# A different order around the gates, the keys and the attention output of a hybrid MLA and RWKV-7 encoder

## The chip, the cores and the metric

The kernel runs on one core of a Trainium2 chip. The metric is the device time of one execution in microseconds (us); three executions are given, and the median is taken. The core has engines that run their own instruction lists side by side and meet only at semaphores: TensorE (PE, matrix products), VectorE (DVE), ScalarE (ACT), GpSimd (POOL) and SyncE (SP, which issues the DMAs). Matrix products land in eight PSUM banks; everything else lies in SBUF. A bank or a tile can be written again only when its last reader is done, so reuse turns into waits between engines.

## The reference

One sequence of 256 positions and width 1024 goes through two layers. Each layer adds half a SwiGLU, then the mixing of two head groups, then half a second SwiGLU. In the mixing, the RMS-normalised input is projected once (`w_in`), and its columns are split:

```python
def layer(x):
    x = x + 0.5 * swiglu_1(rms(x))
    p = rms(x) @ w_in
    y_mla = mla(p[..., :416])          # 8 heads, rope, causal by chunks of 64
    y_rwkv = rwkv7(p[..., 416:])       # 8 heads of 64, per-step state update
    x = x + concat(rms(y_mla) * beta_a, rms(y_rwkv) * beta_r) @ w_out
    return x + 0.5 * swiglu_2(rms(x))

# inside rwkv7, for the heads' r, w, k, v and the gate a:
kk = k * k_k;  kk = kk / norm(kk)
k  = k * (1 + (a - 1) * k_a)
# per step: state = state*w + (state @ -kk)(kk*a)^T + v k^T ;  y = state @ r
y = groupnorm(y) * gain + bias + sum(r * k * r_k) * v;  y = y * g
```

## The kernel before, in words

Everything is float32. A product with a weight is made of three products of rounded parts: ACT writes the rounded part of a weight block (`whi`, L528), DVE writes the rest (`wlo`, L797), and PE multiplies high by high, low by high and high by low (L1330 to L1332). A weight block is 128 by 1024; raw blocks, `whi` and `wlo` each have a ring of three slots. In the program `ahead(i)` is the split of block `i` of the list `MIX_BLOCKS`, on ACT and on DVE alike; the DMA of a block waits for the DVE split three blocks earlier, and an ACT split waits until PE has used the block that held the slot.

A layer is SwiGLU (22 tiles, a loop), mixing, SwiGLU. The mixing is straight-line code, written by hand once for each engine; the tables `MIX_V`, `MIX_A` and `MIX_P` only name the steps of DVE, ACT and PE in their order, so that other engines can wait for a step by name. No planner or scheduler decides anything: the order of the instructions is the order of the code, and each engine runs its own list strictly in that order, so a waiting instruction holds up all behind it on its engine.

Four stretches of the mixing matter here.

**Keys and gates.** PE makes the projection tiles gp, wa, k0 to k3, r0 to r3, v0 to v3 and g0, one of 24 products each, with small work between them. For each tile DVE scales it (L960), does its next weight split (L797), and mixes it with the shifted copy that ACT makes (L967). After tile k3, PE multiplies the latent keys and values (`kvup`) into banks 4 to 7. ACT copies banks 4 and 5 out and DVE banks 6 and 7 (L655, L656, L1046, L1047; step `kv_e` on each), since the sums of squares of the keys (`kkss`, L1522) and the queries' product reuse the banks. `kf` (L683) is the factor 1 + (a - 1) k_a on ACT, `kk` (L1062) the normalised key, `kk2` (L1067) the key times 1 + a; `kmod` (L1087) is the key times `kf`.

**Chunk matrices.** DVE scales `kk` by the decays into `AR` and `bC` (`a_c`, L1077, and `b_c`, L1081). PE needs both for the first chunk products (`gb0`, `gb1`, L1343), which stand between tiles v0 and v1. Two transposing copies (`ti0`, `ti1`) stand behind tile g0 and wait for DVE's scaling of v3 and of g0, since they reuse those tiles' banks. Then come the triangular solves.

**The chunk loop.** Four rounds `c`: PE makes `x`, the attention scores of two heads (`sc`, L1464 and L1465, into banks 2 and 3), `u`, `s` and `y`; DVE copies `x` and `u` out, updates the state, and takes the maximum of the scores (`highest`, L975 to L982); ACT takes the exponentials (`exps`, L604). PE's next scores wait for ACT, which has to have read banks 2 and 3. `kept_y` (L1212) copies two rounds of `y` out; `bonus_half` (L1208) multiplies the bonus, which sits in bank 7.

**The tail.** PE transposes the probabilities (`turned_prob`, L1337 in six groups of four), takes the means of `y` (`mean`, L1715), multiplies the probabilities by the values (`attended`, L1706 to L1708, heads 0 to 3 and then 4 to 7), and the variances (`var`, L1721). ACT copies each group of transposes (`kept_prob`, L745) and squares the centred `y` (`gsq`, L757), which DVE centres (`yc`, L1241). The exponentials of the last two heads, `exps(3)`, stand between.

## Time and profile before

| quantity | value |
|---|---|
| median of three runs | 1216.21 us (1211.78 to 1216.26) |
| the profiled execution | 1216.21 us, of which its span 1214.4 us |
| PE busy | 1161.1 us (96%) |
| DVE busy | 800.0 us (66%) |
| ACT busy | 555.8 us (46%) |
| the chain that ended last | PE 81%, DVE 11%, ACT 5%, issue 2%, DMA 1% |
| PE's waits for DVE's scalings (L960), both layers | 5.7 us in 4 waits, the longest 2.1 us |
| mean granted TensorE clock, of full speed | 0.979 |

The profile is of one execution. Its times count from the start of the span; the mixing of the first layer lies at some 215 to 420 us. The chain is followed back from the last instruction, at each step to what released it. The granted clock is TensorE's, as a share of its 2.4 GHz; 0.5 is 1.2 GHz. A row's figure in square brackets is how long its engine stood idle just before it, and which instruction ended that wait.

### The profile page before, as it was taken

How to read it: one execution, taken by the hardware profiler on the slowest of the kernel's cores; microseconds unless marked ns; L12 is line 12 of the kernel's file. 1: busy time of each engine (PE TensorE's matmuls, PEld its weight loads, DVE VectorE, ACT ScalarE, POOL GpSimd, SP SyncE). 2: the span in 40 equal slices, each digit the busy share in tenths (PEclk: the TensorE clock that was granted, in tenths of full speed). 3: DMA queues.
4: the chain of work that ended last, by engine and by line, in shares of the span. 5: the costliest groups of instructions: out<-in, count | busy, mean ns of one | idle time of the engine just before them, and what ended most of it. 6: DMA issues, size and time to landing. Idle time of an engine off the chain costs nothing.

```text
span 1214.4 us, 27163 instructions
## 1 busy us (share of the span) xinstructions
PE 1161.1 (96%) x10708; PEld 1071.3 (88%) x10708; DVE 800.0 (66%) x1456; ACT 555.8 (46%) x959; POOL 1.7 (0%) x10
## 2 busy tenths in 40 slices
PE   7999999998988999999999999999989899999998
PEld 6999998997967799999989999989978688899997
DVE  4666667787633876666686666678775458666665
ACT  4444445674233444444454444456723234444443
POOL 0000000000000000000000000000000000000000
PEclk8999999999997999999999999999999979999999
DMA  6666666643000366666656666665520004666664
GB/s 181 192 189 184 181 187 176 166 123 104 5 2 1 105 174 189 180 184 189 182 147 191 179 187 189 184 169 154 135 66 4 2 18 139 183 182 188 187 181 133
DMA packets 243958, 173.41 MB, mean 143 GB/s; under 512 B 14428, under 2 KB 228596, under 8 KB 243892
## 3 DMA queue, kind: packets, MB, share of 16 engines
q1 hardware_dynamic: 243892, 172.46, 48.9%
q8 instruction: 50, 0.82, 0.3%
q14 instruction: 16, 0.13, 0.0%
HBM read 171.39 MB, written 1.05 MB: 142 GB/s over the span
## 4 chain that ended last, share of the span: by engine, by line
PE 81%; DVE 11%; ACT 5%; issue 2%; DMA 1%; SPq 0%; DVEq 0%; ACTq 0%
PE bank L1330 22%; PE bank L1331 22%; PE bank L1332 22%; PE bank L1343 8%; DVE wlo L797 2%; PE bank L1337 2%; ACT whi L528 2%; DVE xlo L826 1%; PE bank L1465 1%; PE bank L1367 1%; DMA raw<-in_ffn_w_gate_dram 1%; ACT work L636 0%; PE bank L1706 0%; PE bank L1464 0%; PE bank L1708 0%
## 5 line engine op out<-in xcount | busy, mean ns | idle before, releaser
L797 DVE TENSOR_TENSOR wlo<-raw,whi 128x1024 fp32r<-128x1024 f32 (+1 forms) x322 | 391.9, 1221 | 250.8 <-ACT whi L528 249.9
L1330 PE MATMUL bank<-xhi,whi 128*128 128x256 f32 x1696 | 484.3, 286 | 6.5 <-DVE xlo L826 5.7
L1331 PE MATMUL bank<-xlo,whi 128*128 128x256 f32 x1696 | 480.7, 283 | 0.0
L1332 PE MATMUL bank<-xhi,wlo 128*128 128x256 f32 x1696 | 480.5, 283 | 0.0
L528 ACT ACTIVATE whi<-raw 128x1024 fp32r<-128x1024 f32 (+1 forms) x322 | 338.2, 1052 | 292.3 <-PE bank L1332 267.6
L1330 PEld LDWEIGHTS bank<-xhi,whi 128*128 128x128 f32 x1696 | 325.8, 192 | 13.6 <-issue 8.2
L1331 PEld LDWEIGHTS bank<-xlo,whi 128*128 128x128 f32 x1696 | 326.0, 192 | 3.7 <-issue 0.5
L1332 PEld LDWEIGHTS bank<-xhi,wlo 128*128 128x128 f32 x1696 | 325.9, 192 | 0.0
L1330 PE MATMUL bank<-whi,hhi 128*128 128x512 f32 x352 | 138.7, 394 | 6.8 <-DVE hlo L915 6.8
L1331 PE MATMUL bank<-wlo,hhi 128*128 128x512 f32 x352 | 138.0, 392 | 0.0
L1332 PE MATMUL bank<-whi,hlo 128*128 128x512 f32 x352 | 137.0, 389 | 0.0
L566 ACT ACTIVATE work<-work 128x256 f32<-128x256 f32 x88 | 36.7, 418 | 160.7 <-DVE work L905 160.7
L1330 PEld LDWEIGHTS bank<-whi,hhi 128*128 128x128 f32 x352 | 66.4, 189 | 20.1 <-DVE wlo L797 8.7
L1332 PEld LDWEIGHTS bank<-whi,hlo 128*128 128x128 f32 x352 | 66.1, 188 | 14.5
L1331 PEld LDWEIGHTS bank<-wlo,hhi 128*128 128x128 f32 x352 | 66.4, 189 | 10.5
L1343 PE MATMUL bank<-work 64*64 64x64 f32 (+1 forms) x1728 | 61.8, 222 | 1.1 <-DVE work L1081 1.1
L1343 PEld LDWEIGHTS bank<-work 64*64 64x64 f32 x1728 | 57.4, 135 | 3.0 <-DVE work L1081 1.5
L907 DVE TENSOR_TENSOR work<-bank,R 128x256 f32<-128x256 f32 x88 | 36.7, 417 | 9.8 <-PE bank L1332 9.8
L572 ACT ACTIVATE hhi<-work 128x256 fp32r<-128x256 f32 x88 | 36.8, 418 | 10.0 <-DVE work L912 10.0
L912 DVE SCALAR_TENSOR_TENSOR work<-work 128x256 f32<-128x256 f32 x88 | 37.4, 425 | 3.6
L909 DVE TENSOR_TENSOR work<-work 128x256 f32<-128x256 f32 x88 | 37.4, 425 | 3.0
L915 DVE TENSOR_TENSOR hlo<-work,hhi 128x256 fp32r<-128x256 f32 x88 | 36.9, 419 | 0.0
(221 smaller groups left out, 1045.1 us busy)
## 6 DMA issues: line engine op xcount, KB each, us to landing
raw<-in_ffn_w_gate_dram SPq DMA_DIRECT2D x88, 512.0 KB, 3.9
raw<-in_ffn_w_up_dram SPq DMA_DIRECT2D x88, 512.0 KB, 3.9
raw<-in_ffn_w_down_dram SPq DMA_DIRECT2D x88, 512.0 KB, 3.5
raw<-in_w_in_dram SPq DMA_DIRECT2D x32, 512.0 KB, 3.8
raw<-in_w_out_dram SPq DMA_DIRECT2D x16, 512.0 KB, 3.5
raw<-in_w_q_up_dram SPq DMA_DIRECT2D x4, 384.0 KB, 3.3
xtok<-in_x_dram SPq DMA_DIRECT2D x4, 256.0 KB, 5.3
raw<-in_w_in_dram SPq DMA_DIRECT2D x4, 256.0 KB, 4.3
```

Of the source, the lines that this page charges most:

```text
L528: nc.scalar.activation(whi[:, b.slot, 0:width], raw[:, b.slot, 0:width], ACT.Copy).then_inc(hi_ready, 1)
L566: nc.scalar.activation(ft[:, parity, :], gs[:, parity, :], ACT.Tanh, scale=0.5).then_inc(tanh_done, 1)
L572: nc.scalar.activation(hhi[:, parity, :], ft[:, 2 + parity, :], ACT.Copy).then_inc(hhi_done, 1)
L797: V_.tensor_tensor(wlo[:, b.slot, 0:width], raw[:, b.slot, 0:width], whi[:, b.slot, 0:width].bitcast(F32), ALU.subtract).then_inc(lo_ready, 1)
L907: V_.tensor_tensor(h, u[:, 0:SEQ], R[:], ALU.mult).then_inc(h_steps, 1)
L909: V_.tensor_tensor(h, h, gs[:, parity, :], ALU.mult).then_inc(h_steps, 1)
L912: V_.scalar_tensor_tensor(h, t, 1.0, h, ALU.add, ALU.mult).then_inc(h_steps, 1)
L915: V_.tensor_tensor(hlo[:, parity, :], h, hhi[:, parity, :].bitcast(F32), ALU.subtract).then_inc(hlo_done, 1)
L1330: mm(out, hi, mhi, start=start, stop=False, **kw)
L1331: mm(out, hi, mlo, start=False, stop=False, **kw)
L1332: return mm(out, lo, mhi, start=False, stop=stop, **kw)
L1343: ins = mm(out[half], lhs[half], rhs[half], start=start, stop=stop, **kw)
```

## The change

It has five parts, all in the mixing, so each is executed twice, once in each layer.

1. ACT copies all four banks of keys and values out (eight copies), DVE none; PE no longer waits for DVE there.
2. ACT computes `kf` right behind `lw`, ahead of `kksq` and of those copies, in place of behind tile r3.
3. On DVE the tile r2 goes ahead of `kk` and `kk2`; `kmod` goes right behind `kk2`, and tile r3 with its split ahead of `a_c` and `b_c`. `kk2` is written over `ta` rather than `lc`.
4. In the chunk loop, `kept_y(0)` and `bonus_half(0)` go ahead of `highest` in rounds 1 and 2.
5. In the tail, `mean` goes ahead of the third group of transposes; on ACT `gsq` goes ahead of the third copy and of `exps(3)`; `attended` writes banks 2 and 3 in place of 0 and 1 and so waits for `exps(3)`, and `var` goes to bank 0.

The core of the diff (of the step tables one line; the others follow the code in the same way):

```diff
-         + ["x0", "u0", "s0"] + max_steps(0) + ["x1", "u1", "sa1", "s1"] + max_steps(1)
-         + ["ye0", "x2", "u2", "sa2", "s2"] + max_steps(2) + ["bonus0", "x3", "u3", "ye1", "bonus1"] + max_steps(3)
+         + ["x0", "u0", "s0"] + max_steps(0) + ["x1", "u1", "sa1", "s1", "ye0"] + max_steps(1)
+         + ["x2", "u2", "sa2", "s2", "bonus0"] + max_steps(2) + ["x3", "u3", "ye1", "bonus1"] + max_steps(3)
...
+                act.wait_ge(mix_act.sem, mix_act.at(l, "ta"))
+                for j in range(4):
+                    ins = nc.scalar.activation(kf[:, SEQ * j:SEQ * (j + 1)], ta[:, SEQ * j:SEQ * (j + 1)], ACT.Identity,
+                                               bias=half[:, 8 + j:9 + j], scale=half[:, 12 + j:13 + j])
+                ins.then_inc(mix_act.sem, mix_act.step("kf"))
                 act.wait_ge(mix_dve.sem, mix_dve.at(l, "sh_k3"))
                 for j in range(4):
                     ins = nc.scalar.activation(sc[:, SEQ * j:SEQ * (j + 1)], kT[:, SEQ * j:SEQ * (j + 1)], ACT.Square,
@@ -648,7 +653,7 @@
                 ins.then_inc(mix_act.sem, mix_act.step("kksq"))
                 ahead(12)
                 act.wait_ge(w_used, mixed(l, "kvup"))
-                for j in range(2):
...
-                act.wait_ge(mix_dve.sem, mix_dve.at(l, "kv_e"))
                 squares("ksq", 1, H, 2 * H, True)
...
-                act.wait_ge(mix_act.sem, mix_act.at(l, "ta"))
-                for j in range(4):
-                    ins = nc.scalar.activation(kf[:, SEQ * j:SEQ * (j + 1)], ta[:, SEQ * j:SEQ * (j + 1)], ACT.Identity,
-                                               bias=half[:, 8 + j:9 + j], scale=half[:, 12 + j:13 + j])
-                ins.then_inc(mix_act.sem, mix_act.step("kf"))
                 ahead(19), mu("v0")
...
                 kept_prob(1)
+                act.wait_ge(mix_dve.sem, mix_dve.at(l, "yc"))
+                nc.scalar.activation(ysc, yT, ACT.Square).then_inc(mix_act.sem, mix_act.step("gsq"))
                 kept_prob(2)
                 exps(3)
-                act.wait_ge(mix_dve.sem, mix_dve.at(l, "yc"))
-                nc.scalar.activation(ysc, yT, ACT.Square).then_inc(mix_act.sem, mix_act.step("gsq"))
                 kept_prob(3)
                 kept_prob(4)
                 kept_prob(5)
...
                 ahead(12)
-                dve.wait_ge(w_used, mixed(l, "kvup"))
-                for j in (2, 3):
-                    t, hf = j // 2, j % 2
-                    kv = bank[4 + j][:].rearrange("p (h d) -> p h d", h=4)
-                    h0 = H * t + 4 * hf
-                    V_.tensor_copy(qk[:, 1, h0:h0 + 4, 0:NOPE], kv[:, :, 0:NOPE])
-                    ins = V_.tensor_copy(V[:, t, 4 * hf:4 * hf + 4, :], kv[:, :, NOPE:])
-                ins.then_inc(mix_dve.sem, mix_dve.step("kv_e"))
                 scale("r0"), ahead(13), mixed_with_last("r0")
...
                 scale("r1"), ahead(16), mixed_with_last("r1")
+                scale("r2"), ahead(17), mixed_with_last("r2")
                 dve.wait_ge(mix_pe.sem, mix_pe.at(l, "kkb"))
                 for j in range(4):
                     ins = V_.scalar_tensor_tensor(tiles(kk, j), tiles(kT, j), col("k_k", j),
                                                   bank[4 + j // 2][:, SEQ * (j % 2):SEQ * (j % 2 + 1)], ALU.mult, ALU.mult)
                 ins.then_inc(mix_dve.sem, mix_dve.step("kk"))
                 dve.wait_ge(mix_dve.sem, mix_dve.at(l, "kk"))
-                dve.wait_ge(mix_act.sem, mix_act.at(l, "einv"))
-                V_.scalar_tensor_tensor(lc, ta, 1.0, kk, ALU.add, ALU.mult).then_inc(mix_dve.sem, mix_dve.step("kk2"))
-                scale("r2"), ahead(17), mixed_with_last("r2")
+                V_.scalar_tensor_tensor(ta, ta, 1.0, kk, ALU.add, ALU.mult).then_inc(mix_dve.sem, mix_dve.step("kk2"))
+                V_.tensor_tensor(kmod, kT, kf, ALU.mult).then_inc(mix_dve.sem, mix_dve.step("kmod"))
+                scale("r3"), ahead(18), mixed_with_last("r3")
                 dve.wait_ge(mix_act.sem, mix_act.at(l, "einv"))
                 E_c = E[:].rearrange("p (h c) i -> p c h i", h=HP)
 
...
-                per_chunk(lambda c: V_.scalar_tensor_tensor(grouped(bC)[:, c], chunked(lc)[:, c], 0.5,
+                per_chunk(lambda c: V_.scalar_tensor_tensor(grouped(bC)[:, c], chunked(ta)[:, c], 0.5,
                                                             chunked(einv)[:, c], ALU.mult,
                                                             ALU.mult)).then_inc(mix_dve.sem, mix_dve.step("b_c"))
-                scale("r3"), ahead(18), mixed_with_last("r3")
                 scale("v0"), ahead(19), mixed_with_last("v0")
-                dve.wait_ge(mix_act.sem, mix_act.at(l, "kf"))
-                V_.tensor_tensor(kmod, kT, kf, ALU.mult).then_inc(mix_dve.sem, mix_dve.step("kmod"))
                 scale("v1"), ahead(20), mixed_with_last("v1")
...
+                    if c == 1:
+                        kept_y(0)
+                    if c == 2:
+                        bonus_half(0)
                     if c == 3:
                         kept_y(1)
                         bonus_half(1)
                     highest(c)
-                    if c == 1:
-                        kept_y(0)
-                    if c == 2:
-                        bonus_half(0)
...
-                V_.tensor_scalar(root[:, 0, 0:16], bank[4][:, 0:16], GN_EPS, None,
+                V_.tensor_scalar(root[:, 0, 0:16], bank[0][:, 0:16], GN_EPS, None,
...
-                                           bank[t][:].rearrange("p (b j d) -> p b j d", b=4, j=2),
+                                           bank[2 + t][:].rearrange("p (b j d) -> p b j d", b=4, j=2),
...
                 pe.wait_ge(mix_act.sem, mix_act.at(l, "kv_e"))
-                pe.wait_ge(mix_dve.sem, mix_dve.at(l, "kv_e"))
...
                         pe.wait_ge(mix_act.sem, mix_act.at(l, f"pT{3 * b + 2}"))
+                        pe.wait_ge(mix_act.sem, mix_act.at(l, "ex3"))
                     s, n = slice(DV * h, DV * (h + 1)), slice(P * j, P * (j + 1))
-                    mm(bank[0][:, s], probT[3 * b][:, n], V[:, 0, h, :], start=True, stop=True)
-                    mm(bank[1][:, s], probT[3 * b + 1][:, n], V[:, 0, h, :], start=True, stop=False)
-                    ins = mm(bank[1][:, s], probT[3 * b + 2][:, n], V[:, 1, h, :], start=False, stop=True)
+                    mm(bank[2][:, s], probT[3 * b][:, n], V[:, 0, h, :], start=True, stop=True)
+                    mm(bank[3][:, s], probT[3 * b + 1][:, n], V[:, 0, h, :], start=True, stop=False)
+                    ins = mm(bank[3][:, s], probT[3 * b + 2][:, n], V[:, 1, h, :], start=False, stop=True)
...
-                turned_prob(0), turned_prob(1), turned_prob(2)
+                turned_prob(0), turned_prob(1)
                 pe.wait_ge(mix_dve.sem, mix_dve.at(l, "ye1"))
                 for b in range(2):
                     ins = mm(bank[4 + b][:], con("meanbd"), yT[:, 512 * b:512 * (b + 1)], start=True, stop=True)
                 ins.then_inc(mix_pe.sem, mix_pe.step("mean"))
+                turned_prob(2)
                 for h in range(4):
                     attended(h)
                 pe.wait_ge(mix_act.sem, mix_act.at(l, "gsq"))
                 for j in range(8):
-                    ins = mm(bank[4][:, 2 * j:2 * j + 2], ysc[:, P * j:P * (j + 1)], con("meanbd")[:, 0:P:64],
+                    ins = mm(bank[0][:, 2 * j:2 * j + 2], ysc[:, P * j:P * (j + 1)], con("meanbd")[:, 0:P:64],
```

What now stands in a row, at three places. First DVE, from the mixing of tile r1 to the chunk matrices; L960/L959 is a tile's scaling, L797/L796 the weight split, L967/L966 the mixing, L1062/L1054 is `kk`, L1067/L1058 `kk2`, L1059 `kmod`, L1077/L1069 `a_c` and L1081 `b_c`. Before:

```order
L967 SCALAR_TENSOR_TENSOR work<-scaled,omm,shift 128x256 [waits mix_act]
L1062 SCALAR_TENSOR_TENSOR work<-work,prm,bank 128x256 [waits mix_pe]
L1062 SCALAR_TENSOR_TENSOR work<-work,prm,bank 128x256 x3
L1067 SCALAR_TENSOR_TENSOR work<-work 128x1024 [waits mix_act,mix_dve]
L960 TENSOR_TENSOR scaled<-bank,R 128x256 [waits w_used,mix_dve]
L797 TENSOR_TENSOR wlo<-raw,whi 128x1024 [waits hi_ready]
L967 SCALAR_TENSOR_TENSOR work<-scaled,omm,shift 128x256 [waits mix_act]
L1077 SCALAR_TENSOR_TENSOR work<-work,E 128x4x64 [waits mix_act]
L1077 SCALAR_TENSOR_TENSOR work<-work,E 128x4x64 x3
L1081 SCALAR_TENSOR_TENSOR work<-work 128x256 [waits mix_dve]
L1081 SCALAR_TENSOR_TENSOR work<-work 128x256 x3
```

After, up to the same `a_c`:

```order
L966 SCALAR_TENSOR_TENSOR work<-scaled,omm,shift 128x256 [waits mix_act]
L959 TENSOR_TENSOR scaled<-bank,R 128x256 [waits w_used,mix_dve]
L796 TENSOR_TENSOR wlo<-raw,whi 128x1024 [waits hi_ready]
L966 SCALAR_TENSOR_TENSOR work<-scaled,omm,shift 128x256 [waits mix_act]
L1054 SCALAR_TENSOR_TENSOR work<-work,prm,bank 128x256 [waits mix_pe]
L1054 SCALAR_TENSOR_TENSOR work<-work,prm,bank 128x256 x3
L1058 SCALAR_TENSOR_TENSOR work<-work 128x1024 [waits mix_dve]
L1059 TENSOR_TENSOR work<-work 128x1024
L959 TENSOR_TENSOR scaled<-bank,R 128x256 [waits w_used,mix_dve]
L796 TENSOR_TENSOR wlo<-raw,whi 128x1024 [waits hi_ready]
L966 SCALAR_TENSOR_TENSOR work<-scaled,omm,shift 128x256 [waits mix_act]
L1069 SCALAR_TENSOR_TENSOR work<-work,E 128x4x64 [waits mix_act]
```

Tile r2 and tile r3, each with its split and its mixing, and the 1024-wide `kmod` have moved ahead of `a_c`; `b_c` follows behind that.

Second ACT, from `lw` (L642) to the copies of keys and values; L646 before and L651 after is `kksq`. Before:

```order
L642 ACTIVATE work<-work,half 128x1024 [waits mix_act]
L646 ACTIVATE work<-work,prm 128x256 [waits mix_dve]
L646 ACTIVATE work<-work,prm 128x256 x3
L528 ACTIVATE whi<-raw 128x768 [waits w_used,raw_in0]
L655 ACTIVATE soft<-bank 128x4x64 [waits w_used]
L656 ACTIVATE vals<-bank 128x256
L655 ACTIVATE soft<-bank 128x4x64
L656 ACTIVATE vals<-bank 128x256
```

After, where L646 is `kf` and two of the four pairs of copies are shown, and the others follow:

```order
L642 ACTIVATE work<-work,half 128x1024 [waits mix_act]
L646 ACTIVATE work<-work,half 128x256 [waits mix_act]
L646 ACTIVATE work<-work,half 128x256 x3
L651 ACTIVATE work<-work,prm 128x256 [waits mix_dve]
L651 ACTIVATE work<-work,prm 128x256 x3
L528 ACTIVATE whi<-raw 128x768 [waits w_used,raw_in0]
L660 ACTIVATE soft<-bank 128x4x64 [waits w_used]
L661 ACTIVATE vals<-bank 128x256
L660 ACTIVATE soft<-bank 128x4x64
L661 ACTIVATE vals<-bank 128x256
```

`kf` (four instructions) stands ahead of `kksq`, and behind the split stand eight copies in place of four.

Third the tail. PE's transposes (L1337/L1326), means (L1715/L1704) and the first product of `attended` (L1706/L1695). Before:

```order
L1337 MATMUL bank<-cst,soft 128x128 [waits mix_dve]
L1337 MATMUL bank<-cst,soft 128x128 x3
L1337 MATMUL bank<-cst,soft 128x128 [waits mix_act]
L1337 MATMUL bank<-cst,soft 128x128 x3
L1715 MATMUL bank<-work,cst 128x512 [waits mix_dve]
L1715 MATMUL bank<-work,cst 128x512
L1706 MATMUL bank<-vals,work 128x64 [waits mix_act]
```

After:

```order
L1326 MATMUL bank<-cst,soft 128x128 [waits mix_dve]
L1326 MATMUL bank<-cst,soft 128x128 x3
L1704 MATMUL bank<-work,cst 128x512 [waits mix_dve]
L1704 MATMUL bank<-work,cst 128x512
L1326 MATMUL bank<-cst,soft 128x128 [waits mix_act]
L1326 MATMUL bank<-cst,soft 128x128 x3
L1695 MATMUL bank<-vals,work 128x64 [waits mix_act]
```

The means stand one group of transposes earlier. And ACT in the same place, with L745/L744 the copies of the transposes, L604 `exps(3)` and L757/L754 `gsq`. Before:

```order
L745 ACTIVATE work<-bank 128x512 [waits mix_pe] x3
L604 ACTIVATE soft,stat<-bank,stat 128x128 [waits mix_dve]
L604 ACTIVATE soft,stat<-bank,stat 128x128
L604 ACTIVATE soft,stat<-bank,stat 128x256 x2
L757 ACTIVATE work<-work 128x1024 [waits mix_dve]
L745 ACTIVATE work<-bank 128x512 [waits mix_pe] x3
```

After:

```order
L744 ACTIVATE work<-bank 128x512 [waits mix_pe] x2
L754 ACTIVATE work<-work 128x1024 [waits mix_dve]
L744 ACTIVATE work<-bank 128x512 [waits mix_pe]
L604 ACTIVATE soft,stat<-bank,stat 128x128 [waits mix_dve]
L604 ACTIVATE soft,stat<-bank,stat 128x128
L604 ACTIVATE soft,stat<-bank,stat 128x256 x2
L744 ACTIVATE work<-bank 128x512 [waits mix_pe] x3
```

`gsq`, with its wait for DVE, now stands ahead of `exps(3)`, and the products of `attended` stand behind `exps(3)`.

## Rows read from the trace of the kernel before

**Rows 1.** Windows: stretch, length, busy PE, PEld, DVE, ACT, POOL, granted clock, DMA.

```profile
252.00:256.00 4.00, 4.00 (x16) 4.00 (x15) 2.50 (x10) 1.54 (x3) 0.00 (x0) 0.59 0.43 122
378.00:395.00 17.00, 14.86 (x69) 14.04 (x69) 5.80 (x19) 4.69 (x11) 0.00 (x0) 0.50 0.00 0
```

**Rows 2.** Timeline (start, us, instruction, idle before), ACT: copies of keys, values; `kf`.

```profile
246.61 0.36 ACT L655 ACTIVATE soft<-bank 128x256 f32<-128x256 f32 x1
...
247.40 0.39 ACT L656 ACTIVATE vals<-bank 128x256 f32<-128x256 f32 x1
...
271.49 2.06 ACT L683 ACTIVATE work<-work,half 128x256 f32<-128x256 f32 x4
```

**Rows 3.** Timeline of PE: the sums of squares `kkss`.

```profile
249.17 1.92 PE L1522 MATMUL bank<-cst,work 128*128 128x2 f32 x16 [1.19 <-DVE vals L1047]
```

**Rows 4.** Timeline of ACT: the split that waits for tile r2.

```profile
264.54 1.06 ACT L528 ACTIVATE whi<-raw 128x1024 fp32r<-128x1024 f32 x1 [0.56 <-PE bank L1332]
```

**Rows 5.** Timeline of DVE: `kk`, `kk2`, tile r2, `a_c`.

```profile
263.25 1.65 DVE L1062 SCALAR_TENSOR_TENSOR work<-work,prm,bank 128x256 f32<-128x256 f32 x4
264.93 1.22 DVE L1067 SCALAR_TENSOR_TENSOR work<-work 128x1024 f32<-128x1024 f32 x1
266.07 0.42 DVE L960 TENSOR_TENSOR scaled<-bank,R 128x256 f32<-128x256 f32 x1
...
267.94 1.42 DVE L1077 SCALAR_TENSOR_TENSOR work<-work,E 128x256 f32<-128x256 f32 x4
```

**Rows 6.** Timeline of PE: `gb0`, tile v1, the transposes behind v3, `ti1`.

```profile
270.76 1.44 PE L1343 MATMUL bank<-work 64*64 64x64 f32 x42 [0.56 <-DVE work L1081]
...
272.77 0.38 PE L1330 MATMUL bank<-xhi,whi 128*128 128x256 f32 x1
...
282.44 2.12 PE L1550 MATMUL bank<-work,cst 128*128 128x512 f32 x4 [0.78 <-DVE work L1095]
...
291.42 4.26 PE L1343 MATMUL bank<-cst,work 64*64 64x64 f32 x96 [2.05 <-DVE scaled L960]
```

**Rows 7.** Timeline of DVE: the split behind tile v1's scaling.

```profile
278.97 1.23 DVE L797 TENSOR_TENSOR wlo<-raw,whi 128x1024 fp32r<-128x1024 f32 x1 [1.35 <-ACT whi L528]
```

**Rows 8.** Timeline of DVE in the chunk loop: `highest(1)`, `kept_y(0)`, `highest(2)`.

```profile
353.27 0.17 DVE L975 MEMSET bank<- 64x128 f32 x1
...
354.74 0.68 DVE L1212 COPY work<-bank 128x512 f32<-128x512 f32 x1
...
361.81 0.17 DVE L975 MEMSET bank<- 64x128 f32 x1
```

**Rows 9.** Timeline of PE in the chunk loop: end of round 1, later scores, bonus.

```profile
353.44 0.28 PE L1343 MATMUL bank<-work 64*64 64x64 f32 x4
...
357.00 0.49 PE L1464 MATMUL bank<-work 96*128 96x128 f32 x2 [1.14 <-ACT soft L604]
...
364.02 1.13 PE L1646 MATMUL bank<-work,cst 128*128 128x512 f32 x2 [1.76 <-DVE work L1208]
...
366.16 0.49 PE L1464 MATMUL bank<-work 96*128 96x128 f32 x2
```

**Rows 10.** Timeline of PE in the tail: transposes, means, `attended`, `var`, `attended`.

```profile
371.88 1.09 PE L1337 MATMUL bank<-cst,soft 128*128 128x128 f32 x8 [0.80 <-DVE work L1208]
372.81 1.88 PE L1715 MATMUL bank<-work,cst 128*128 128x512 f32 x4
374.53 0.33 PE L1706 MATMUL bank<-vals,work 128*128 128x64 f32 x2
...
377.23 2.76 PE L1721 MATMUL bank<-cst,work 128*128 128x2 f32 x16
...
383.43 0.69 PE L1706 MATMUL bank<-vals,work 128*128 128x64 f32 x2 [0.69 <-ACT work L745]
```

**Rows 11.** Timeline of ACT in the tail: copies ahead of `exps(3)`, `gsq`.

```profile
372.57 1.08 ACT L745 ACTIVATE work<-bank 128x512 f32<-128x512 f32 x2 [0.86 <-PE bank L1337]
...
376.12 1.06 ACT L757 ACTIVATE work<-work 128x1024 f32<-128x1024 f32 x1 [0.49 <-DVE work L1241]
```

15 lines of the change are left out of this document (8 added, 7 removed).

## The prediction

> **What bounds the kernel now.** I read the table of busy times first: PE is busy for 96% of the span, DVE for 66% and ACT for 46%, and the chain that ended last runs 81% over PE. Outside the mixing PE is fed without gaps, and nothing there is changed, so the change can only act where PE waits, or is made to wait, in the two mixings. Next I read PE's waits, then the timelines of PE, DVE and ACT around each. In the first mixing PE waits 1.19 us ahead of `kkss` for the last DVE copy of the values [rows 3], 0.56 us ahead of `gb0` for `b_c`, 0.78 us behind tile v3 and 2.05 us ahead of `ti1` [rows 6]. In the chunk loop it waits 1.14 us for the exponentials of round 1 and 1.76 us for the bonus [rows 9], in the tail 0.80 and 0.69 us [rows 10]. So in these stretches PE is only just the bound: DVE, and in the loop DVE then ACT, sit right behind it. The question for each move is therefore whether the step that PE waits for comes earlier or later. The table shows the waits for DVE's scalings four times in the run, which is the same pattern in both layers; I price the first mixing and double it.
>
> I last read the windows for the clock. In the 4 us behind the first wait the mean granted clock was 0.59, part of them at 1.2 GHz and part at 2.4, which is (1 − 0.59) × 4 = 1.6 us of full-clock work lost; from 378 to 395 it was 0.50 throughout, 1.2 GHz [rows 1].
>
> All times below are on the clock of the trace before; a lateness is stated beside them.
>
> **Part by part: the copies and `kf`.** On ACT a copy of keys or values starts 0.26 us behind the last (three steps from 246.61 to 247.40), and `kf` takes 2.06 us for its four pieces, about 1.96 of it to the next start [rows 2]. ACT's copies ended at 247.40 + 0.39 = 247.79. Now `kf` stands ahead of them, and four more follow, 4 × 0.26 = 1.05: they end at 247.79 + 1.96 + 1.05 = 250.80. PE had to wait for DVE until 249.17 [rows 3]; it now waits for ACT until 250.83, 1.66 us later. Queued behind that wait on PE are the sums of squares, both query products and tile r1, so all of these go back by 1.66. ACT's own next steps, the exponentials and the splits behind the query products, wait for PE and go back as much. DVE loses four copies, but has nothing to do with the time: its next work waits for `kkss` or for ACT's splits. That `kf` no longer stands behind r3 frees 2 us of ACT there, ahead of splits that mostly wait for PE; I value it at nothing.
>
> **The order around `a_c` and `b_c`.** Here stands the largest step. Before, DVE did `kk`, `kk2`, tile r2, `a_c`, `b_c` and PE took `gb0` at 270.76, having waited 0.56, so tile v0 ended at 270.20 [rows 5, 6]. Now DVE must have tile r2 before `kk`. PE ended r2 at about 264.5, the moment at which ACT's next split was let go [rows 4]. From there: scaling 264.5; ACT's split ends at 265.6; DVE's split 1.13 and mixing 0.40 follow, giving 267.1. Then `kk` 1.65 gives 268.8, `kk2` 1.14 gives 269.9, `kmod`, as wide as `kk2`, 1.14 gives 271.1. Tile r3 with scaling, split and mixing is the 1.87 from 266.07 to 267.94, giving 272.9. `a_c` and `b_c` together are 270.76 − 267.94 = 2.8 [rows 5, 6], giving 275.75. That is 5.0 us later than 270.76, and with the 1.66 from above `gb0` starts at 277.4, 6.6 us late. PE idles from 271.9 to 277.4, 5.5 us. Behind the waiting `gb0` stand the tiles v1 to v3 and everything after.
>
> Part of this comes back, since DVE has tile r3 and `kmod` behind it. `gb` is 2.0 us and a tile (281.66 − 272.77) ÷ 3 = 3.0 [rows 6], so v1 ends at 277.4 + 5.0 = 282.4. ACT's next split needs v1 gone and ends at 283.5, and DVE's split starts then. Before, that split started at 278.97 [rows 7] and `ti1` was let go at 291.42 − 0.05 [rows 6]; between them DVE ran without a pause, and its list there is unchanged. So `ti1` comes at 283.5 + 12.4 = 295.9, **4.5 us late**. PE's other tiles are hidden under this DVE chain. What is 6.6 at `gb0` is 4.5 here. The bounds of the term: 1.7, if everything that the later `b_c` adds came back, and 6.6, if nothing did. I take 4.5.
>
> **The chunk loop.** `highest(1)` began at 353.27, while PE's round 1 had its last `y` until 353.44 + 0.28 = 353.72 [rows 8, 9]. With `kept_y(0)` ahead, DVE waits for that `y`, copies 0.60 (0.68 less the usual overlap of 0.08) and begins `highest(1)` at 354.35, 1.08 late. PE already waited for exactly this (1.14 at 357.00), so the scores go back by 1.08. In round 2 the bonus goes ahead of `highest(2)`, which adds a further 0.60. From `highest` to the scores was 357.00 − 353.27 = 3.73, so round 2's exponentials were ready at 361.81 + 3.73 = 365.54, and scores 3 started at 366.16 with 0.62 to spare. Now they come at 365.54 + 1.08 + 0.60 = 367.2. That is 1.06 late, no later than before this round. The 1.76 that PE waited for the bonus goes, and PE waits the same time for ACT instead; it is no gain. **The loop costs 1.1 us** (bounds 0.6, were `y` no obstacle, and 1.7).
>
> **The tail.** PE's means come half of the 0.93 for two groups of transposes earlier, 0.47 [rows 10]. So ACT starts `gsq` at 376.12 − 0.47 = 375.65; it takes 0.96, giving 376.6. The third copy (0.5) gives 377.1. Only then come `exps(3)`, which took from 372.57 + 1.08 − 0.1 = 373.55 to 376.12 − 0.49 = 375.63 [rows 11], 2.08: they end at 379.2. `attended` waits for them where it started at 374.53 before [rows 10]. **It is 4.7 us late.** Behind the waiting product stand `var`, three groups of transposes, the second half of `attended`, and by DVE the norms of both heads' outputs, which all need them. Nothing of these can run under the wait, as PE's list is in order. That `gsq` is done early is worth nothing, since `var` stands behind `attended`. The other banks cost nothing: DVE's product `o` has read banks 2 and 3 before the transposes into them, a wait that was there. Bounds: 3.2, if `gsq`'s wait for DVE were the only thing put ahead and the centring came 1.5 earlier, and 5.2, if nothing came earlier.
>
> **Loads.** SP moves nothing. Its loads wait for DVE's splits, those of r2 and r3 are later, but the blocks they make room for are split over 10 us after; hidden.
>
> **The clock.** PE's first half of `attended` took 377.23 − 374.53 = 2.7 us at full clock; a pair of records was 0.33 there and 0.69 at 383.43, at half [rows 10]. The new start lies 4.7 us later, after a standstill of as much, inside what was at half clock already from 378. So it costs another 2.6; I take 2.5. The 5.5 us of idle ahead of `gb0` are longer than the 1.19 behind which 1.6 us were lost [rows 1, 3]. A like loss acts on v1's end, that is, on the path. Some of it may fall into the wait; I take 1.2, bounds 0 and 1.6. Together 3.7 a layer, bounds 0 and 4.2.
>
> The Trainium skill (TensorE: Matmul & The Clock Gate, Part 1, The HAM clock gate) says that the throttled clock is the default and that activity releases it. That speaks against a change that adds long waits: by this rule both new waits are followed by half clock and the clock's term stands. If the clock instead followed only what rows 1 show at these places, the term would be 2.5 or less.
>
> **The sum.** 4.5 + 1.1 + 4.7 + 3.7 = 14.0 us a layer, 28.0 for two. The profiled execution took 1216.21, its span 1214.4 and 1.8 around it, and it is the median itself, so 1216.2 + 28.0 = **1244.2 us**.
>
> **The rivals.**
>
> Late steps, clock as before. The waits come, but the clock recovers inside them: 10.3 a layer, 1216.2 + 20.6 = 1236.8. For it: in the loop, with waits up to 1.76, no drop is near. Against it: the drop behind 1.19 us [rows 1, 3].
>
> The lateness at `b_c` is absorbed. Then only the 1.66 of `kkss` passes, 1.7 + 1.1 + 4.7 + 2.5 = 10.0 at the most, and with a half-price clock 8.0: 1232 to 1236. For it: DVE has 3.0 us less to do behind `b_c`. Against it: that chain begins with v1, which cannot start earlier than `gb0` ends.
>
> Worse than priced. A half-clock stretch more behind each of the three new waits, 3 × 1.6 less what is counted, about 3 a layer: 1250 to 1256.
>
> Faster. The mechanism is DVE's relief: four copies fewer and tile r3 with `kmod` off the chain behind v1. Then the 0.78 behind v3, the 2.05 ahead of `ti1` and the other wait for a scaling (5.7 ÷ 2 − 2.05 = 0.8 in the table) go, some 3.6 a layer, 1209. It decides from the point at which `b_c` is ready before v0 ends, at 271.9; by my walk it is ready at 277.4, 5.5 too late, and `exps(3)` would have to stay ahead of `attended` too.
>
> No change: gains of that kind just outweigh late steps. Nothing speaks for it but that signs could cancel.
>
> **How the numbers follow.** Forecast with all terms 0.55; clock as before 0.20; absorbed 0.10; worse 0.08; no change 0.03; faster 0.04. The likeliest alone spans 1238 to 1250, from the bounds of the terms (the `b_c` term down by 2 a layer and the clock down by 1; up by 2 and 1). For 8 in 10 I add the two cases below it down to 1231, and up to 1253. This kernel's measurements tell about 0.5%, 6 us, from no change; slower by more than that has the first four cases, 0.93.
>
> **What would show it.** In the profile after: PE's `kkss` released by ACT's copies, some 2.8 us idle; `gb0` released by `b_c` after 5 to 6 us idle, the largest wait of the run; `ti1` about 4.5 us later than 291.42; the scores of round 2 later by 1 more, and the bonus wait gone while the scores of round 3 wait for ACT; the first product of `attended` released by ACT L604 after 4 to 5 us idle, and half clock from near there on. Wrong would be: `gb0` less than 3 us late (the tile r2 would not have been the obstacle), `attended` less than 3 us late, a mixing that is as long as before, or the granted clock at 1.00 behind `gb0`.

## The result, and the profile after

The changed kernel takes **1253.6 us** in the median of four runs (1247.09 to 1259.53), the kernel before 1216.2. The ratio is 1.032, 95% interval 1.025 to 1.038. The forecast was 1244.2 with a range of 1231 to 1253, so the sign was right and the size was too small: 37.4 us against 28.0.

The profiled execution of the changed kernel took 1246.77 us, 30.6 more than that of the kernel before. It is the fastest of the five that were timed. Its span, its busy times and its chain of waits, from the page:

```profile
core 0: 1245.0 us, clock 0.968
...
PE 1170.7 (94%) x10708; PEld 1081.1 (87%) x10708; DVE 797.7 (64%) x1448; ACT 558.1 (45%) x967; POOL 1.7 (0%) x10
...
PE 82%; DVE 10%; ACT 5%; issue 2%; DMA 1%; SPq 0%; DVEq 0%; ACTq 0%
```

PE is busy for 9.6 us more than before, with the same number and shapes of products: more of them run at half clock, and the mean granted clock fell from 0.979 to 0.968. DVE and ACT do the same work as before in a longer span. The table of PE's waits (in total, times, longest) has new heads of the list:

```profile
PE bank L1332 <- DVE work L1073: 11.2, 2, 5.6
PE bank L1695 <- ACT soft L604: 9.3, 2, 4.7
...
PE bank L1453 <- ACT soft L604: 5.6, 4, 2.4
PE bank L1510 <- ACT vals L661: 5.6, 2, 2.8
PE bank L1332 <- DVE scaled L959: 4.1, 2, 2.1
```

These are `gb0`, `attended`, the scores of the loop, `kkss` and `ti1`, each once or twice a layer. In the timeline of PE (start, length, instruction, idle before it) the first layer's are:

```profile
251.69 1.95 PE L1510 MATMUL bank<-cst,work 128*128 128x2 f32 x16 [2.81 <-ACT vals L661]
...
278.38 3.68 PE L1332 MATMUL bank<-work 64*64 64x64 f32 x64 [5.62 <-DVE work L1073]
...
299.79 3.01 PE L1332 MATMUL bank<-cst,work 64*64 64x64 f32 x96 [2.06 <-DVE scaled L959]
...
365.02 0.49 PE L1453 MATMUL bank<-work 96*128 96x128 f32 x2 [2.35 <-ACT soft L604]
...
375.66 0.49 PE L1453 MATMUL bank<-work 96*128 96x128 f32 x2 [0.50 <-ACT soft L604]
...
388.84 0.66 PE L1695 MATMUL bank<-vals,work 128*128 128x64 f32 x2 [4.65 <-ACT soft L604]
```

They answer to [rows 3, 6, 9, 10]. All of this trace lies 0.91 us late from its first 32 us on, in code that the change leaves as it was (granted clock 0.70 and 0.96 in the first two stretches of 20 us, against 0.74 and 1.00 before). Less that, `kkss` is 1.6 us late, `gb0` 6.7, `ti1` 7.5, and the first `attended` 13.4. The windows (granted clock in the column ahead of the DMA's share) of the stretches behind the waits, the fourth line being behind `kkss` of the second layer:

```profile
278.00:285.00 7.00, 6.62 (x80) 6.51 (x81) 2.18 (x4) 3.82 (x19) 0.00 (x0) 0.55 0.26 79
366.00:374.00 8.00, 7.47 (x102) 5.86 (x100) 3.37 (x9) 0.48 (x3) 0.00 (x0) 0.57 0.01 2
386.00:400.00 14.00, 11.16 (x52) 10.82 (x52) 2.33 (x13) 3.90 (x12) 0.00 (x0) 0.53 0.01 1
864.00:872.00 8.00, 7.71 (x32) 7.72 (x33) 4.41 (x15) 3.77 (x20) 0.00 (x0) 0.57 0.51 131
```

Of the kernel before, the same place in the second layer, ahead of which PE had stood still for 1.18 us, was at full clock:

```profile
849.00:857.00 8.00, 7.91 (x56) 7.94 (x57) 6.35 (x18) 5.93 (x24) 0.00 (x0) 1.00 0.52 134
```

So there is half clock behind `gb0`, in the loop and behind `attended`, and in the second layer behind `kkss` too; the kernel before had it behind `kkss` in the first layer alone, and in the tail [rows 1]. Lateness against the kernel before, in us from the start of each layer's key and value products, cumulative:

| up to | forecast | layer 1 | layer 2 |
|---|---|---|---|
| `kkss` | 1.7 | 1.6 | 1.6 |
| `gb0` | 6.6 | 6.7 | 9.9 |
| `ti1` | 5.7 | 7.5 | 10.8 |
| first scores of the loop | 5.7 | 5.9 | 9.2 |
| scores of round 2 | 6.8 | 7.1 | 10.4 |
| transposes at the head of the tail | 6.8 | 8.6 | 11.8 |
| `attended` | 11.5 | 13.4 | 16.6 |
| end of the mixing | 14.0 | 12.8 | 16.9 |

The forecast's column counts the 1.2 of the clock behind `gb0` from `ti1` on and the 2.5 of the tail at the end. 0.9 + 12.8 + 16.9 is the 30.6 by which the profiled execution is longer. Every new wait is where it was forecast; layer 2 has 3.2 more from `gb0` on, and (1 − 0.57) × 8 = 3.4 is what the half clock took there. Between `ti1` and the loop both layers win back 1.6: `ti1` takes 3.01 us where it took 4.26 at [rows 6], so a stretch of half clock that the kernel before has there is gone. The forecast had nothing for this.

### The profile page after: what moved, and what is told of

Its sections match the earlier page's. It is cut to its first block, busy times and chain, and to the rows that moved or that the text cites. A ratio compares the mean times of both kernels' runs of the same rounds, so it can differ in the third digit from the quotient of the medians.

```text
span 1245.0 us, 27163 instructions
## 1 busy us (share of the span) xinstructions
PE 1170.7 (94%) x10708; PEld 1081.1 (87%) x10708; DVE 797.7 (64%) x1448; ACT 558.1 (45%) x967; POOL 1.7 (0%) x10
## 4 chain that ended last, share of the span: by engine, by line
PE 82%; DVE 10%; ACT 5%; issue 2%; DMA 1%; SPq 0%; DVEq 0%; ACTq 0%
PE bank L1319 22%; PE bank L1320 22%; PE bank L1321 22%; PE bank L1332 9%; DVE wlo L796 2%; PE bank L1326 1%; DVE xlo L825 1%; ACT whi L528 1%; ACT soft L604 1%; PE bank L1454 1%; DMA raw<-in_ffn_w_gate_dram 1%; PE bank L1711 1%; PE bank L1695 0%; ACT work L636 0%; PE bank L1453 0%
## 5 line engine op out<-in xcount | busy, mean ns | idle before, releaser
L796 DVE TENSOR_TENSOR wlo<-raw,whi 128x1024 fp32r<-128x1024 f32 (+1 forms) x322 | 392.0, 1221 | 258.0 <-ACT whi L528 256.9
L1332 PE MATMUL bank<-work 64*64 64x64 f32 (+1 forms) x1728 | 66.1, 231 | 11.2 <-DVE work L1073 11.2
L1320 PEld LDWEIGHTS bank<-wlo,hhi 128*128 128x128 f32 x352 | 66.4, 189 | 10.4
L1332 PEld LDWEIGHTS bank<-work 64*64 64x64 f32 x1728 | 61.6, 143 | 13.1 <-DVE work L1073 11.7
L906 DVE TENSOR_TENSOR work<-bank,R 128x256 f32<-128x256 f32 x88 | 36.7, 417 | 9.8 <-PE bank L1321 9.8
L911 DVE SCALAR_TENSOR_TENSOR work<-work 128x256 f32<-128x256 f32 x88 | 37.4, 425 | 3.6
L908 DVE TENSOR_TENSOR work<-work 128x256 f32<-128x256 f32 x88 | 37.4, 425 | 3.0
L904 DVE TENSOR_TENSOR work<-bank,R 128x256 f32<-128x256 f32 x88 | 36.9, 419 | 0.1
```

Source lines behind the costliest of these rows:

```text
L796: V_.tensor_tensor(wlo[:, b.slot, 0:width], raw[:, b.slot, 0:width], whi[:, b.slot, 0:width].bitcast(F32), ALU.subtract).then_inc(lo_ready, 1)
L904: V_.tensor_tensor(gs[:, parity, :], g[:, 0:SEQ], R[:], ALU.mult).then_inc(h_steps, 1)
L906: V_.tensor_tensor(h, u[:, 0:SEQ], R[:], ALU.mult).then_inc(h_steps, 1)
L908: V_.tensor_tensor(h, h, gs[:, parity, :], ALU.mult).then_inc(h_steps, 1)
L911: V_.scalar_tensor_tensor(h, t, 1.0, h, ALU.add, ALU.mult).then_inc(h_steps, 1)
L1320: mm(out, hi, mlo, start=False, stop=False, **kw)
```

## The experiments

The theory: the late steps are as walked, and what is missing in the sum is half clock that the new waits set off. The rival: lateness that the walk through the lists did not see. All kernels below compute the same output; where products are added, they multiply zeros into a bank that is free, and nothing reads them. "Before" has 1213.5 to 1214.8 us in these comparisons.

**The change again.** `same` is the changed kernel a second time.

> The changed kernel once more, unaltered. Theory A (the spread is half clock that in some executions lasts longer behind the new waits): its executions again lie over some 10 us, and those with a longer time show a lower granted clock, about half of the added time at half clock. The trace of before took 51 us at half clock in 1214 us; a time of 1258 us would go with 110 us. Rival C: times differ with the granted clock the same.

1249.47 us (1246.91 to 1255.79, six runs), ratio 1.030 (1.027 to 1.032). So the cost is 36.0 us in this comparison. Time and granted clock go together: its fastest run (1246.91) had a clock of 0.968, its slowest (1255.79) 0.959; in the first series 1246.77 went with 0.968 and 1259.53 with 0.955. The kernel before moves by less, 1208.7 us at 0.989 to 1216.3 at 0.979. Windows of the stretch behind `attended`, of the trace of `same`:

```profile
386.00:400.00 14.00, 9.72 (x46) 9.75 (x47) 1.72 (x7) 3.57 (x11) 0.00 (x0) 0.56 0.00 1
400.00:415.00 15.00, 12.86 (x58) 11.94 (x57) 5.29 (x15) 4.62 (x11) 0.00 (x0) 0.50 0.00 0
```

and of the first trace of the changed kernel:

```profile
400.00:415.00 15.00, 12.37 (x78) 10.74 (x77) 8.13 (x16) 4.98 (x11) 0.00 (x0) 0.99 0.01 2
```

Largely the same instructions (the second half of `attended` begins at 402.40 in the one and at 400.96 in the other) ran at 1.2 GHz in one execution and at 2.4 GHz in the other. The order of the code sets how late a step is, but not fully at which clock it runs. At the end of the two mixings `same` is 20.3 and 15.2 us late, the first trace 12.8 and 16.9.

**Undoing one part of the change.** `u_keys` takes part 3 back (the order around `a_c` and `b_c`), `u_tail` part 5, `u_loop` part 4. The edit of `u_loop`, as an example:

```diff
-                    if c == 1:
-                        kept_y(0)
-                    if c == 2:
-                        bonus_half(0)
                     if c == 3:
                         kept_y(1)
                         bonus_half(1)
                     highest(c)
+                    if c == 1:
+                        kept_y(0)
+                    if c == 2:
+                        bonus_half(0)
```

> The change without its part 3: on DVE the order kk, kk2, tile r2, a_c, b_c, tile r3 as before; kf stays early on ACT and all else as changed. Theory A (each new wait adds its own length, and the half clock behind it more): the 5.6 us wait of PE ahead of gb0 falls to under 1 us, ti1 comes 4 to 5 us earlier a layer and the half clock behind gb0 goes, so 9 to 14 us less than the changed kernel, 1236 to 1244 us. Rival B (DVE's work is only shifted, the wait comes back at ti1): under 4 us less, and the waits ahead of ti0 and ti1 grow to over 4 us a layer. Rival C (the extra time over the forecast comes from somewhere outside the mixing): the spread from run to run stays at 12 us.

1237.31 us, ratio 1.019 (1.015 to 1.023): 12.2 less than 1249.47. (The kernel before is 1.3 us slower in the comparison of these three kernels than in that of `same`; against it each of the three gives back 1.3 us more than is said here.) `gb0` is back at a wait of 0.56 us. The lateness of `kkss`, 1.6 us, is still 1.7 at `gb0` of the first layer, and 0.2 at `ti1`: without the new order it is taken back. But the clock did not come back, 0.964 to 0.975; windows of its trace, the second of a stretch that is at 1.00 with the whole change:

```profile
278.00:285.00 7.00, 7.00 (x53) 6.30 (x52) 5.68 (x9) 4.04 (x11) 0.00 (x0) 1.00 0.41 142
...
374.00:386.00 12.00, 7.35 (x34) 6.14 (x32) 2.58 (x6) 4.11 (x11) 0.00 (x0) 0.73 0.00 1
```

Half clock went from behind `gb0` and turned up ahead of `attended`. In the second layer the stretch behind `kkss` still cost 3.2 us.

> The change without its part 5: means behind the third transposes, gsq behind exps(3), attended in banks 0 and 1 without the wait for exps(3). Theory A: the 4.65 us wait ahead of attended goes, the tail is as long as before, 9 to 16 us less than the changed kernel, 1235 to 1242 us. Rival B (the exponentials would have held up something else of the tail anyway): under 4 us less.

1236.09 us, ratio 1.017 (1.014 to 1.020): 13.4 less, where the forecast had 2 × (4.7 + 2.5) = 14.4 for the tail.

> The change without its part 4: kept_y(0) and bonus_half(0) behind highest again. Theory A: the scores of round 2 come 1.2 us earlier a layer, the bonus wait of 1.8 us returns and the wait for ACT ahead of the scores of round 3 goes; with the half clock in the loop (366 to 373 us of the changed trace) still there 2 us less, 3 to 7 us less if that half clock goes too, 1246 to 1251 us. Rival B (the loop is paced by the bonus): no change or up to 2 us more.

1243.6 us (1242.54 to 1251.28), ratio 1.026 (1.022 to 1.030): 5.9 less, where the walk had 2.2. Its trace, the window of the loop and the bonus, shows where more comes from:

```profile
366.00:374.00 8.00, 5.71 (x119) 4.32 (x119) 3.37 (x9) 2.08 (x8) 0.00 (x0) 1.00 0.01 2
...
372.48 1.13 PE L1634 MATMUL bank<-work,cst 128*128 128x512 f32 x2 [1.77 <-DVE work L1197]
```

The bonus wait is back at 1.77, and the half clock in the loop (0.57 with the change) is gone. I had priced no clock there at all.

**One part alone on the kernel before.** `o_copies` is part 1 alone, `o_keys` parts 2 and 3, `o_loop` part 4, `o_tail` part 5. Their edits are those of the change, part by part.

> The kernel before with part 1 alone, kf in its old place: ACT's eight copies end at 247.8 + 1.05 = 248.8, 0.3 us ahead of DVE's at 249.1. Theory A: kkss 0.3 us earlier and 1.3 us of DVE work gone, time 0 to 1 us under before. Rival D (the wait there is worth nothing, DVE paces the stretch behind): no change.

1213.9 us, ratio 1.000 (0.999 to 1.001). The copies by themselves cost nothing.

> The kernel before with part 4 alone. Theory A (late scores and nothing more): 2.2 us over before. Theory A with the clock (waits of 2.35 us in the loop let the clock fall in the loop): 4 to 8 us over, with a granted clock of 0.5 somewhere between 358 and 372 us.

1217.2 us (1213.34 to 1223.45, ten runs), ratio 1.004 (1.002 to 1.006): 3.7 us, 2.2 forecast. The window of its loop:

```profile
366.00:374.00 8.00, 5.99 (x92) 5.09 (x88) 1.28 (x3) 1.89 (x8) 0.00 (x0) 0.79 0.00 0
```

> The kernel before with part 5 alone. Theory A: attended starts 4.7 us later in each layer and 1 to 3 us of half clock come on top in the tail, 10 to 15 us over before. Rival B: the tail was at half clock already, so only the wait counts, 9 to 10 us.

1229.36 us, ratio 1.012 (1.009 to 1.015): 15.9 us, 14.4 forecast. Waits and order are as walked: `attended` after 4.65 us.

> The kernel before with parts 2 and 3 alone: kf early on ACT, tiles r2 and r3 and kmod ahead of a_c on DVE. ACT's two pairs of copies end 2.0 us later, kkss 0.6 us later than before. Theory A (sum of late steps): gb0 is 5.6 us late, ti1 3.5 us, and half clock of two stretches behind gb0 adds 1 to 2: 9 to 13 us over before. Rival B (the parts lean on one another): under 5 us.

1233.12 us, ratio 1.016 (1.013 to 1.018): **19.6 us, where the forecast gave 11.4** to keys and copies together. In its trace, the timeline of PE and then of DVE:

```profile
252.06 2.77 PE L1520 MATMUL bank<-cst,work 128*128 128x2 f32 x16 [3.15 <-DVE vals L1047]
...
300.59 4.56 PE L1341 MATMUL bank<-cst,work 64*64 64x64 f32 x96 [2.05 <-DVE scaled L960]
...
249.63 0.96 DVE L797 TENSOR_TENSOR wlo<-raw,whi 128x768 fp32r<-128x768 f32 x1 [1.87 <-ACT whi L528]
...
251.50 0.42 DVE L1047 COPY vals<-bank 128x256 f32<-128x256 f32 x1
```

Without part 1, `kf` delays ACT's split, DVE's split waits 1.87 us for it, and DVE's own copies stand behind: `kkss` is 2.9 us later than at [rows 3], 1.9 less the 1.0 by which this trace lies late as a whole, rather than the 0.6 I had given `kf`. So 1.3 us of lateness a layer was unseen in this kernel, though not in the whole change, where ACT's copies release `kkss` and it is 1.6 late as walked; and the rival had to be told apart from the clock. `gb0` is 8.5 late in both layers, `ti1` 8.2 and 9.2. The four parts sum to 0.4 + 19.6 + 3.7 + 15.9 = 39.6 us against 36.0 together.

**Taking the half clock away.** `fill_both` is the change with 22 zero products ahead of PE's wait for `b_c` and 19 ahead of its wait for `exps(3)`; `fill_three` has 11 more ahead of `kkss`.

```diff
+                keep_clock(6, 22)
                 pe.wait_ge(mix_dve.sem, mix_dve.at(l, "b_c"))
                 for b in range(2):
...
                 turned_prob(2)
+                keep_clock(1, 19)
                 for h in range(4):
```

> The changed kernel with products of zeros (bf16, 128x512, results unused) on PE while it waits: 22 ahead of the wait for b_c into bank 6, 19 ahead of the wait for exps(3) into bank 1. No other work is moved. Theory A (part of the loss, and the spread of 12 us between runs, is the half clock that follows the long waits): the clock stays full behind both waits, the time falls by 8 to 16 us to 1238 to 1246 us and the spread falls below 4 us. Rival C (the spread has another cause): the spread stays at 12 us and the time within 3 us of 1253.

1240.65 us (1239.13 to 1241.95), ratio 1.022 (1.020 to 1.024). Timeline of PE and windows of its trace:

```profile
279.10 2.08 PE L1332 MATMUL bank<-work 64*64 64x64 f32 x64 [0.85 <-DVE work L1073]
...
386.99 0.41 PE L1696 MATMUL bank<-vals,work 128*128 128x64 f32 x2 [0.55 <-ACT soft L604]
...
278.00:285.00 7.00, 6.15 (x98) 5.84 (x97) 3.33 (x8) 4.48 (x20) 0.00 (x0) 1.00 0.35 115
387.00:400.00 13.00, 12.31 (x74) 11.68 (x75) 2.93 (x14) 1.79 (x3) 0.00 (x0) 0.66 0.00 0
```

`gb0` starts no earlier than with the change, but takes 2.08 us in place of 3.68, and the window behind it is at 1.00 in place of 0.55. Behind `attended` the products begin at full clock, 0.41 us for a pair in place of 0.66, but the window is only at 0.66. The run is 8.8 us shorter than the change, by products that do nothing, and its four runs lie within 2.8 us where those of the change lay 9 and 12 apart in its two series.

> The changed kernel with products of zeros under three waits: 11 into bank 2 ahead of the wait for the copies of keys and values, 22 into bank 6 ahead of b_c, 19 into bank 1 ahead of exps(3). Theory A: the clock is full behind all three, the time is that of the waits alone, 1236 to 1239 us, and the spread under 3 us. Rival D (the first wait does not matter to the clock): as with two fills, 1240 to 1241 us.

1240.24 us, ratio 1.021 (1.019 to 1.023), above the 1236 to 1239 expected. The 11 ahead of `kkss` bring nothing more. What is left over the kernel before, 26.8 us, is 6.2 more than the 20.6 of the rival "clock as before"; these runs still have a mean granted clock of 0.975 to 0.979, and the kernel before 0.979 to 0.989. The first mixing of this trace comes nearest to the walk without the clock. Timeline of PE, `gb0`, `ti1` and `attended`:

```profile
278.34 2.08 PE L1332 MATMUL bank<-work 64*64 64x64 f32 x64 [0.86 <-DVE work L1073]
...
297.13 4.56 PE L1332 MATMUL bank<-cst,work 64*64 64x64 f32 x96 [2.06 <-DVE scaled L959]
...
386.24 0.41 PE L1698 MATMUL bank<-vals,work 128*128 128x64 f32 x2 [0.55 <-ACT soft L604]
```

Less the 0.86 by which this trace lies late, `gb0` is 6.7 late, `ti1` 4.9 and `attended` 10.85; the walk had 6.6, 4.5 and 10.3. So the late steps are the walked ones to 0.6 us, and what goes beyond 2 × 10.85 = 21.7 us is clock, as far as one layer of one trace can say.

`fill_keys` is `o_keys` with 11 zero products ahead of `kkss` and 22 ahead of `gb0`.

> The kernel before with only kf and the order around a_c and b_c changed (these two alone were measured at 1233.1 us, 20 above the kernel before), and with zero products of PE that nothing reads put ahead of its two long waits: 11 ahead of kkss, 22 ahead of gb0. The lateness stays as it was (kkss about 2 us, gb0 about 6.6, ti1 about 6 us late); only the clock can change. If the part that my sum missed is half clock behind these waits: 1224 to 1228 us, the granted clock of the run up from 0.971 to 0.978 or more, and the 4 us behind each of the two waits at 0.9 or more. Rival, the missing part is lateness that my walk did not see (ACT's kf holds back the split that DVE's own copies stand behind): the time stays within 2 us of 1233, at a higher clock or not.

1224.14 us (1215.98 to 1228.52, ten runs), ratio 1.007 (1.005 to 1.010). The unused products give back 19.6 − 10.2 = 9.4 us, where 2 × 1.2 = 2.4 was priced for the clock, and lateness alone cannot give that. Timeline of PE and windows:

```profile
279.84 2.08 PE L1341 MATMUL bank<-work 64*64 64x64 f32 x64 [0.86 <-DVE work L1082]
...
298.63 3.02 PE L1341 MATMUL bank<-cst,work 64*64 64x64 f32 x96 [2.06 <-DVE scaled L960]
...
256.00:262.00 6.00, 6.00 (x29) 6.00 (x29) 2.24 (x4) 2.78 (x5) 0.00 (x0) 0.68 0.10 15
276.00:284.00 8.00, 7.14 (x96) 5.27 (x95) 5.64 (x13) 4.21 (x17) 0.00 (x0) 1.00 0.40 126
```

But not all of it came back behind `gb0`. The traces of `o_keys` and of this kernel differ by 7.2 us. Less each one's own delay at the start, `gb0` is 8.5 late with and without the products, and `ti1` 6.7 in both layers in place of 8.2 and 9.2: 1.5 and 2.5 us came back. Another 1.5 came back behind `ti1` of the first layer and 1.2 in the tail of the second, where no product was added. And that 10.2 us stay, near the 2 × 4.5 = 9.0 of the walk, is luck: `ti1` is 6.7 late rather than 4.5, and in the first layer 2.7 of it are gone by the end of the mixing, since the kernel before has half clock behind `ti1` and in its tail. So the rival does not explain the excess of `o_keys`, but 1.3 us a layer of it, at `kkss`, are its own.

One half of my expectation missed: behind `kkss` the clock stayed at 0.68, although the filled wait was only 0.70 us long. Filling the wait helped behind `gb0`, and did not behind `kkss`.

**`kf` alone.** `o_kf` is the kernel before with `kf` moved on ACT and nothing else.

```diff
                 nc.scalar.activation(zl, zl, ACT.Identity, bias=half[:, 16:17],
                                      scale=-DECAY / 2).then_inc(mix_act.sem, mix_act.step("lw"))
+                act.wait_ge(mix_act.sem, mix_act.at(l, "ta"))
+                for j in range(4):
+                    ins = nc.scalar.activation(kf[:, SEQ * j:SEQ * (j + 1)], ...
```

> The kernel before with kf alone moved on ACT, from behind tile r3 to ahead of the key squares. My walk ahead of the result had DVE's copies untouched by this and would give 0.6 us a layer, 1215 us. The trace of the kernel with kf and the order moved together shows kkss 2 us later, waited 3.15 us, released by DVE's copies: if that is kf's doing, kkss here starts some 2 us late as well, and with what the longer standstill does to the clock the run takes 1218 to 1222 us. If it takes 1213 to 1215, the 2 us are taken back behind kkss or came from the order.

1215.18 us, ratio 1.001 (1.000 to 1.002). Its timeline of PE at `kkss` and `ti1`:

```profile
251.38 2.17 PE L1522 MATMUL bank<-cst,work 128*128 128x2 f32 x16 [3.09 <-DVE vals L1047]
...
292.20 3.02 PE L1343 MATMUL bank<-cst,work 64*64 64x64 f32 x96 [2.05 <-DVE scaled L960]
```

Less the 0.3 by which this trace lies late, `kkss` is 1.9 later than at [rows 3], and `ti1` 0.5 later than at [rows 6]: the wait is real, and most of it is taken back behind it, in the stretch that DVE paces. The standstill was followed by half clock, as the same window that was at 1.00 in the kernel before shows:

```profile
849.00:857.00 8.00, 8.00 (x45) 8.00 (x46) 5.48 (x16) 4.58 (x21) 0.00 (x0) 0.79 0.43 121
```

Here `gb0` is 3.5 late and `ti1` 2.0. In return `ti1` itself ran at full clock (3.02 us in place of 4.26), and the first scores of the loop are 1.1 early in the first layer and 0.5 late in the second. The run costs 0.6 us a layer, hardly told from nothing. The walk's 1.2 for both layers was right by its sum, but by luck: it had the wrong size at `kkss`, and half clock that came and went behind it made up for that.

**The same trick on the kernel before.** Since the kernel before ran at half clock from 378 to 395 [rows 1], it has something to gain from such products too. `b_fill_waits` has 4 ahead of `kkss` and 3 and 8 ahead of `ti0` and `ti1`; `b_fill_tail` has 4 behind the wait for `gsq`, 3 ahead of the second half of `attended` and 6 ahead of the wait for `o`; `b_fill_all` has both sets. The set of the tail:

```diff
                 pe.wait_ge(mix_act.sem, mix_act.at(l, "gsq"))
+                keep_clock(3, 4)
...
+                keep_clock(3, 3)
                 for h in range(4, 8):
...
+                keep_clock(3, 6)
                 pe.wait_ge(mix_dve.sem, mix_dve.at(l, "o"))
```

> The kernel before with products of zeros under its own waits: 4 ahead of kkss, 3 and 8 ahead of ti0 and ti1. Theory A: the half clock behind these waits (252 to 256 us, 293 to 296 us) goes; up to 1.6 us in each place and layer, but DVE paces the stretch behind gb0, so 2 to 5 us less than the kernel before. Rival D (half clock there is hidden under DVE's work): no change.

1213.48 us, ratio 1.000 (0.999 to 1.002), no gain. Its window of the tail has 0.60 where [rows 1] has 0.50:

```profile
378.00:395.00 17.00, 14.61 (x72) 13.45 (x73) 7.49 (x23) 4.58 (x11) 0.00 (x0) 0.60 0.00 0
```

> The kernel before with products of zeros in its tail: 4 behind the wait for gsq, 3 ahead of the second half of attended, 6 ahead of the wait for o, 13 in all, 2.9 us at full clock, of which 2.1 us fall into waits that PE has there. Theory A: if they keep the clock up from 378 to 395 us, where it was at half in the trace of before, up to 8 us a layer come back less 1 us of fill, 1204 to 1214 us; if they don't, the fill itself costs 1 to 3 us a layer, 1218 to 1222 us.

1208.16 us, ratio 0.995 (0.993 to 0.997). A second time, with more runs:

> The kernel before with the unused products of the tail alone, a second time, beside b_fill_all. If the gain is real: 1206 to 1210 us, ratio 0.993 to 0.997 with an interval that leaves out 1. If the first measurement was luck: 1212 to 1214.

1210.34 us (1206.78 to 1218.96, twelve runs), ratio 0.998 (0.995 to 1.000). The gain is real but unsteady: its runs reach from a clock of 0.993 to one of 0.980.

> The kernel before with both sets of unused zero products: those ahead of kkss, ti0 and ti1 (4, 3, 8), which alone gave no change, and those of the tail (4, 3, 6), which alone gave 0.9947. If the first set is worth nothing because the clock lost there is short and not on the path: 1207 to 1209 us, ratio 0.993 to 0.996. If the two reinforce each other: below 1206. If the added products cost more than they give: above 1210.

**1205.26 us** (1204.51 to 1205.97, six runs), ratio 0.992 (0.991 to 0.994). This beats both kernels, the one before by 8.7 us and the changed one by 44. Clock of its span and windows of both tails:

```profile
core 0: 1203.1 us, clock 0.993
...
378.00:395.00 17.00, 16.01 (x97) 12.85 (x97) 10.90 (x27) 6.60 (x13) 0.00 (x0) 1.00 0.05 8
975.00:989.00 14.00, 13.30 (x77) 10.87 (x77) 9.13 (x16) 4.91 (x10) 0.00 (x0) 1.00 0.10 26
```

Both sets together gave more than their sum (0.0 and 3.6 to 5.3 us against 8.7), and the spread was small: 1.5 us over six runs. Against the first series of the tail's set the intervals overlap, so "more than the sum" is likely and not shown. Why the set that gave nothing alone should make the other one dependable stays open. My expectation of 1207 to 1209 was a little too high; "the two reinforce each other" is what happened.

## Why the prediction was wrong in size, step by step

**Copies and `kf`: right.** `kkss` was to be released by ACT's copies, 2.8 us idle, 1.66 late; it was 2.8 and 1.6, in both layers. It passes to `gb0` whole, as walked (6.7 = 1.6 + 5.1), but only together with the new order: in `u_keys` 0.2 of it is left at `ti1`.

**The order around `a_c` and `b_c`: the walk was right.** In the timeline of DVE after:

```profile
267.11 0.42 DVE L959 TENSOR_TENSOR scaled<-bank,R 128x256 f32<-128x256 f32 x1 [1.22 <-PE bank L1321]
...
269.73 1.65 DVE L1054 SCALAR_TENSOR_TENSOR work<-work,prm,bank 128x256 f32<-128x256 f32 x4
...
275.55 1.43 DVE L1069 SCALAR_TENSOR_TENSOR work<-work,E 128x256 f32<-128x256 f32 x4
276.89 1.43 DVE L1073 SCALAR_TENSOR_TENSOR work<-work 128x256 f32<-128x256 f32 x4
```

With the 0.91 and the 1.66 added, the walk had tile r2's scaling at 267.1, `kk` at 269.7 and `gb0` at 278.3; they came at 267.11, 269.73 and 278.38. The idle time was 5.62 where 5.5 was forecast. `ti1` was 7.5 late in layer 1 where 4.5 of lateness and 1.2 of clock were forecast, and 10.8 in layer 2; with the clock held up behind `gb0` it was 4.9 late (`fill_three`, layer 1).

**The loop: the waits right, the sum too small.** Scores of round 2 came 1.2 later (1.1 forecast), the bonus wait went and gave nothing, ACT releases the scores of round 3. But the tail began a further 1.5 and 1.4 late, because round 2 ran at half clock in the layer shown. Alone the part cost 3.7 us in place of 2.2.

**The tail: the wait right, its clock too dear.** 4.8 us later at `attended` in both layers, after 4.65 idle, where 4.7 and 4 to 5 were forecast. Timeline of ACT after, `gsq`, the third copy and the first of `exps(3)`:

```profile
385.19 1.06 ACT L754 ACTIVATE work<-work 128x1024 f32<-128x1024 f32 x1 [2.51 <-DVE work L1230]
386.15 0.58 ACT L744 ACTIVATE work<-bank 128x512 f32<-128x512 f32 x1
386.62 0.45 ACT L604 ACTIVATE soft<-bank,stat 128x128 f32<-128x128 f32 x1
```

By the walk, with the 0.91 and the 8.6 by which the tail began late, they come at 385.2, 386.1 and 386.6. The part cost 15.9 us alone, and undoing it gave 13.4, where 14.4 was forecast. The half clock that was to cost 2.5 here is less in the layers shown: the whole tail is longer by 12.8 − 8.6 = 4.2 and 16.9 − 11.8 = 5.1 in place of 7.2, since the tail before had half clock of its own. In the first layer of `same` it is longer by 20.3 − 11.6 = 8.7.

**The clock: this is the step that failed.** It was priced at 3.7 us a layer with bounds of 0 and 4.2, of which 1.2 behind `gb0` (0 to 1.6). By the runs it is at least 4.6 a layer, (1249.47 − 1240.24) ÷ 2, what `fill_three` gave back, and 7.2 if all that goes beyond the 21.7 of late steps in `fill_three` is clock, (36.0 − 21.7) ÷ 2. In the first trace, beside the steps of `fill_three`, half clock cost 0 and 3.2 us behind `kkss`, 2.6 and 2.7 behind `gb0` (1.2 was priced), and 1.5 and 1.4 in the loop; behind `ti1` 1.6 a layer came back. Behind `gb0` of `same` it was 1.6 and 1.2, so that price fits one execution and not the other. There were three mistakes in that term. I took 1.6 us, the loss behind [rows 3], as the most that could be lost behind `gb0`; from 278 to 285 it was (1 − 0.55) × 7 = 3.2. I doubled the first layer, in which the kernel before already paid for half clock behind `kkss` [rows 1]; in the second it did not, so the change pays there in full, 3.2 us more at `gb0`. And I gave the loop none, 1.5 a layer in that trace. The 0.50 and 0.59 that I read as facts of places were those of one execution.

**The range.** The median of the first series, 1253.6, lies just above the upper end of 1253, and that of the second, 1249.5, inside; which of the two comes is luck, and the clock's term was too small for both. The upper end was the forecast plus the bounds of the terms. It left out that one kernel's executions differ by their clock: 1246.8 to 1259.5 us for the changed one. The kernel before was shown with three times within 4.5 us, and I took this for the spread of the changed one, too. The rival "worse than priced", a half-clock stretch more behind each of the three new waits, 1250 to 1256, is nearest to what came, and it had 8 in 100 of the chance; its places were not quite these, since the loop is not among them and the tail cost less than priced. "Clock as before", 1236.8, was not reached even with the unused products, 1240. "Absorbed" fails on `ti1`: 4.9 us late with the clock held up, where only 1.7 were to pass.

The Trainium skill (TensorE: Matmul & The Clock Gate, Part 1, The HAM clock gate) was weighed ahead of the result by its rule that full clock is what activity releases: both long waits were to be followed by half clock. The trace agrees, 0.55 behind `gb0` and 0.53 behind `attended`, and so does `fill_both`, where activity without use brought 0.55 to 1.00. `o_kf` agrees as well, 0.79 behind a standstill of 3.1 us, though there the whole change costs only 1.2 us.

What stays open is which stretches fall to half clock in a given execution. `same` and the first trace differ behind 400 with the same code, undoing the key part moved half clock elsewhere (so that it took back 12.2 us where the part alone costs 19.6), and `fill_keys` kept half clock behind a filled wait.

## What to carry to other kernels

A walk through the in-order lists gave the new waits of the whole change to a few tenths of a microsecond; the time they cost depends on the granted clock behind them, and this has to be read in every layer and in more than one execution, not in one layer and doubled. Where PE has to stand still, it can multiply zeros into a free bank: this cost nothing that can be measured here and gave 9 us to the changed kernel and 8.7 to the one before, and fewer waits at half clock also mean a smaller spread. And when the clock is part of the sum, the range has to be as wide as executions of one kernel differ.

## What the runs showed of the hardware

Executions of one kernel on one core differ by up to 1%, and the granted clock with them: ten runs of `fill_keys` lie between 1215.98 us (clock 0.990) and 1228.52 (0.976). The Trainium skill (TensorE: Matmul & The Clock Gate, Part 1, What's actually happening) puts what the rise to full clock costs below 1% of a typical span, and says that the number of products ahead of it varies from run to run. That it varies agrees; the size only for the kernel before (8.7 us of 1214, by `b_fill_all`), while the changed kernel's executions alone lie 12.8 us apart, 1.0%.

The share of the time that comes back is smaller than the clock column says. From the kernel before to `b_fill_all` the profiled clock rose from 0.979 to 0.993, which is 0.021 × 1214.4 − 0.007 × 1203.1 = 17 us of full-clock work, and the time fell by 1216.2 − 1204.9 = 11.3. I had not expected either that PE can be busy for 13 of 15 us and still run at 0.50 throughout, as in `same` from 400 to 415. With the two sets of added products, both tails of the kernel before are at 1.00.
